# Probability-value products that stream 64 columns of one head in place of 128 columns of two

## The edit

The streamed operand is the 64 value columns of the turn's own head, where it was the aligned 128 columns that hold the head and its neighbour. The result occupies columns 0 to 63 of the PSUM row, and VectorE reads it from there. The stationary operand and the number of products stay.

```diff
-                        v0 -= v0 % P
                         js = (4,) if t is None else range(5)
                         for j in js:
-                            val = tm[:, 0, v0:v0 + P] if t is None else \
-                                cv[:, v0:v0 + P] if j == 4 else tm[:, 1 + j, v0:v0 + P]
-                            mm = pe.matmul(lp[1][:, f % 2, 0:P], pts[:, f % 2, j * P:(j + 1) * P], val,
+                            val = tm[:, 0, v0:v0 + HD] if t is None else \
+                                cv[:, v0:v0 + HD] if j == 4 else tm[:, 1 + j, v0:v0 + HD]
+                            mm = pe.matmul(lp[1][:, f % 2, 0:HD], pts[:, f % 2, j * P:(j + 1) * P], val,
                                            start=(j == js[0]), stop=(j == 4))
...
-                        o = (h // 2 if kind == "swa" else h) % 2 * HD
                         ve.wait_ge(pv_done, 1 + f0 + f + 1)
                         own.wait()
                         where = 0 if t is None else tile + t
-                        ve.tensor_scalar(otm[:, where, col:col + 64], lp[1][:, f % 2, o:o + HD], rv[:, q:q + 1], None, ALU.mult)\
+                        ve.tensor_scalar(otm[:, where, col:col + 64], lp[1][:, f % 2, 0:HD], rv[:, q:q + 1], None, ALU.mult)\
                             .then_inc(o_out, 1)
```

## What the kernel has to compute

```python
# context tokens (dense_attn), latent tokens (na_latent, swa_latent)
o = jnp.einsum('bhgqk,bkhd->bqhgd', p.astype(v.dtype), v)
o = (jnp.einsum('brnhqk,brnkhd->brnqhd', p[..., :kk], vg)
     + jnp.einsum('brnhqk,bkhd->brnqhd', p[..., kk:], cv))
# differential attention: two softmax maps, one product
a = p[:, :, 0] - lam * p[:, :, 1]
return jnp.einsum('bhqk,bkhd->bqhd', a.astype(v.dtype), v)
```

## Baseline

| | |
|---|---|
| median of 3 runs | 2949.17 us (2943.51 to 2962.62) |
| span of the profiled execution | 2935.3 us |
| PE busy / weight loads busy | 2626.5 / 2380.8 us |
| DVE / ACT / POOL busy | 984.1 / 574.5 / 1223.0 us |
| L506 on PE, busy (816 matmuls with `tm` + 192 with `cv`) | 139.3 us for the 816 |
| L506, share of the chain that ended last | 5% |
| L491, share of the chain that ended last | 5% |

### One profiled run, no edit

How to read it: one execution, slowest core, us unless ns; L and a number is a source line. 1 busy time by engine, 2 the same in 40 slices (tenths; PEclk the granted TensorE clock), 3 DMA queues, 4 the chain that set the end, 5 groups by cost and what they waited for, 6 DMA issues and landing times.

```text
span 2935.3 us, 42778 instructions
## 1 busy us (share of the span) xinstructions
PE 2626.5 (89%) x16100; PEld 2380.8 (81%) x16100; DVE 984.1 (34%) x1545; ACT 574.5 (20%) x936; POOL 1223.0 (42%) x500
## 2 busy tenths in 40 slices
PE   6998996888888899999979999968888898999998
PEld 5985675777778799999969766667777787999998
DVE  4024455444445411111230254554444453111112
ACT  3103444111111211001020143431111112100000
POOL 1531003443444466566525300034434444665663
PEclk8997898989889999999989978978888899999999
DMA  5221011222221122222332211112222211221232
GB/s 202 72 74 51 29 62 40 81 81 96 80 80 57 57 71 82 69 71 75 115 106 79 79 42 36 46 56 81 89 83 85 82 54 57 72 88 63 71 107 102
DMA packets 60511, 222.09 MB, mean 76 GB/s; under 512 B 6800, under 2 KB 8464, under 8 KB 60048
## 3 DMA queue, kind: packets, MB, share of 16 engines
q1 hardware_dynamic: 60432, 221.12, 22.4%
HBM read 217.16 MB, written 3.93 MB: 75 GB/s over the span
## 4 chain that ended last, share of the span: by engine, by line
PE 81%; DVE 12%; issue 3%; ACT 2%; DMA 1%; DVEq 0%; SPq 0%; ACTq 0%
PE lp L415 59%; DVE small_lo L1075 5%; PE lp L506 5%; PE ss L491 5%; PE ss L444 3%; DVE tmp L1089 2%; PE lp L518 2%; DMA small<-ada 1%; DVE tmp L1085 1%; PE lp L536 1%; PE ss L492 1%; PE lp L582 1%; DVE mg L864 1%; PE ss L487 1%; PE ss L576 0%
## 5 line engine op out<-in xcount | busy, mean ns | idle before, releaser
L415 PEld LDWEIGHTS lp<-H,wr 128*128 128x128 f32 x9792 | 1516.9, 196 | 98.6 <-DVE H L877 41.6
L415 PE MATMUL lp<-H,wr 128*128 128x320 f32 x9792 | 1534.2, 318 | 69.8 <-DVE H L877 39.7
L375 POOL TENSOR_TENSOR wr<-wst,con 128x1024 fp32r<-128x1024 f32 (+2 forms) x236 | 497.5, 2108 | 1229.7 <-PE lp L415 1063.8
L377 POOL TENSOR_TENSOR wr<-wst,wr 128x1024 fp32r<-128x1024 f32 (+2 forms) x236 | 690.0, 2924 | 18.5
L415 PE MATMUL lp<-G,wr 128*128 128x320 f32 x2112 | 310.4, 308 | 0.0
L415 PEld LDWEIGHTS lp<-G,wr 128*128 128x128 f32 x2112 | 309.9, 188 | 0.0
L1075 DVE TENSOR_TENSOR small_lo<-small,small_hi 128x1024 fp32r<-128x1024 f32 x64 | 208.6, 3260 | 4.4 <-ACT small_hi L796 1.9
L1138 DVE TENSOR_TENSOR tmp<-lp,tmp 128x640 f32<-128x640 f32 x44 | 36.3, 825 | 495.8 <-PE lp L415 495.8
L444 PE MATMUL ss<-small_hi,cds 128*4 128x512 f32 x128 | 65.0, 508 | 139.4 <-DVE small_lo L1075 139.0
L805 ACT ACTIVATE tmp<-lp,vc 128x640 f32<-128x640 f32 x64 | 50.9, 795 | 587.2 <-PE lp L415 587.1
L1085 DVE TENSOR_TENSOR tmp<-lp,tmp 128x640 f32<-128x640 f32 x48 | 39.6, 825 | 374.6 <-PE lp L415 374.6
(11 more groups left out here) (139 smaller groups left out, 1880.1 us busy)
## 6 DMA issues: line engine op xcount, KB each, us to landing
wst<-wff SPq DMA_DIRECT2D x88, 512.0 KB, 3.3
wst<-wgu SPq DMA_DIRECT2D x64, 640.0 KB, 4.5
small<-adb SPq DMA_DIRECT2D x64, 512.0 KB, 3.3
wst<-win SPq DMA_DIRECT2D x36, 512.0 KB, 3.3
bt<-bias SPq DMA_DIRECT2D x40, 320.0 KB, 3.2
adae<-ada SPq DMA_DIRECT2D x12, 1024.0 KB, 6.2
wst<-wfa SPq DMA_DIRECT2D x16, 768.0 KB, 4.3
wst<-wfb SPq DMA_DIRECT2D x16, 640.0 KB, 3.8
```

Source lines behind the costliest of these rows:

```text
L375: pool.tensor_tensor(wr[:, s, 0, 0:w], wst[:, s, 0:w], con[:, C_ONE:C_ONE + 1].to_broadcast([P, w]), ALU.mult).then_inc(w_hi[s], 1)
L377: pool.tensor_tensor(wr[:, s, 1, 0:w], wst[:, s, 0:w], wr[:, s, 0, 0:w].bitcast(F32), ALU.subtract).then_inc(w_lo[s], 1)
L415: mm = pe.matmul(out[:, h, 0:TH], w[wi], act[:, ai, k, h * TH:(h + 1) * TH], start=first and i == 0, stop=last and i == 2)
```

## Timing with the edit

The change makes the kernel slower: 3186.64 us (median of 4 runs, 3183.19 to 3190.86) against 2953.28 us for the kernel before (4 runs, one more than above), a ratio of 1.08 (95% interval 1.075 to 1.085).

A forecast was written before the change was run, and what follows sets the result against it. The prediction took TensorE to bound the kernel in its 96 latent turns, 3.13 us apart; savings of 2 to 11 us off 2949.17 us, put at 4 us, gave 2945 us, range 2922 to 2968.

The forecast's parts named there:

- TensorE bounds the latent turns, and the weight loads set the pace of the probability-value group, so halving its columns saves next to nothing: 96 latent turns: ten weight loads stay and hide 128 columns almost wholly, so 64 columns save 0.03 to 0.10 us a turn.
- The sum therefore is 2 to 11 us off: Whole kernel: 1.5 to 10 us from 96 latent turns plus about 1 us from 24 context turns, off 2949.17 us.
- The clock as the way to slower, 20 of 96 turns, 2997 us, chance 0.10: Latent turns: fewer columns lower the clock, 20 turns some 2.6 us longer, about 2997 us; slower by over 1%, chance 0.10.
- the row that the forecast took for it: Profile row of the gappy context stretch, granted clock 0.61 against 0.99 in a full one, cited for the clock falling.

## Review

### Why the prediction was wrong

The main cause of the outcome is TensorE's granted clock. The latent attention consists of 96 turns: for one head and 128 tokens, the scores, the probability-value group (five products, recorded as ten matmuls, each with a weight load) and the transposes. In this stage of both layers the clock was 0.50 from end to end, where it had been 0.89 and 0.91, and the stage grew from 196.2 to 321.2 us and from 195.0 to 321.6 us: 252 us, with the whole profiled execution 246.6 us longer.

The forecast was 2945 us, within 2922 to 2968; it measured 3186.64 us. Point by point:

- *TensorE bounds the latent turns, and the weight loads set the pace of the probability-value group, so halving its columns saves next to nothing.* Right, also in size. The forecast had 0.03 to 0.10 us a turn. With a dense stretch of matmuls placed ahead of narrow turns to bring the clock up, the ten matmuls of 64 columns took 1.26 us, where those of 128 had taken 1.31 us at the same clock: 0.05 us, some 5 us over 96 turns. The weight loads set that floor: in the traces the matmuls of such a group, each with its load, start 0.11 us after one another, with 128 and with 64 columns, and also with a single column, as in a run that added six such matmuls a turn to the kernel before. The Trainium skill, "TensorE: Matmul & The Clock Gate", section on LDWEIGHTS, says that a load's time goes by its columns and not by its rows; the trace before agrees, with a median of 184 ns for the loads of 64 and 32 rows at the first scores (L491) and 192 ns for those of 128 rows at the products (L506).
- *The sum therefore is 2 to 11 us off.* This is the step that failed. The sum priced columns as time and put the clock at nothing; measured, the clock cost the two latent stages 252 us. Streaming columns hidden behind loads cost no time, but they kept the array at work, and the granted clock went by that. Taking them away left TensorE as busy in the trace as before (313.96 of 321.20 us, against 187.62 of 196.20) with less done inside it.
- *The clock as the way to slower, 20 of 96 turns, 2997 us, chance 0.10.* The mechanism was right, and both its size and its chance were far too small: all 96 turns ran at the lower level. 64 of them grew by 2.69 us (3.13 to 5.82; the forecast had 2.6) and the 32 differential ones, which the forecast had also taken for turns of 3.13 us, by 3.89 us (4.55 to 8.44), 297 us in all; the kernel before had already lost an estimated 39 us of that, by its clock of 0.89 and 0.91 (0.11 x 196.2 + 0.09 x 195.0), which leaves 258 us, beside the 252 measured. The warning stood in the trace before: at 340.4 us the clock had fallen after 20 us of matmuls without a gap, in differential turns, whose scores work over 32 rows. So a fall in this stage needed no idle time, and the row that the forecast took for it was of a stretch in which TensorE waits.

What shows that the array's work is behind it, and not the width as such: with 96 columns the clock was 0.79 in the first layer's latent stage and 0.72 in the second's, and the kernel took 2992.5 us, between the two. With 128 columns kept and the products contracted over 64 of 128 keys, the clock fell to 0.56 and 0.64 and the kernel took 3083.8 us, although a part of the turns had become shorter. With 64 columns kept and the scores contracted over 128 partitions in place of 64 or 32, the clock went to 0.95 and 0.96 and the kernel took 2875.6 us (most of that gain through shorter turns, see below). So rows count as well as columns. It fits that in the kernel before and in the experiments all 31 falls of the clock in these stages that had no idle time ahead came right behind scores over 32 rows. After a dense stretch had raised the clock, four narrow turns kept it and the next lost it, without idle time; all of them had scores over 32 rows, so this does not show what narrow turns with 64-row scores would do.

The trace and the Trainium skill differ on one point. The Trainium skill, "TensorE: Matmul & The Clock Gate", Part 1 on the clock gate, says that the gate follows how busy TensorE has been, and its practical advice is to leave no idle gaps. Here TensorE was 98% busy for 321 us and the clock did not rise; the measurement decides, and busy time as the trace records it is not what is followed.

What stays open is how the work is counted. With the columns and rows of before, but 384 of a turn's columns in one of its five products and 64 in each of the others, the clock was only 0.61 and the kernel took 3154.3 us; with six weight loads a turn added to the kernel before, which makes the turn longer still (3.80 against 3.50 us at the higher clock), it was 0.77. A plain sum of rows times columns over a turn, or over its time, does not put these two in order. Open too is whether the 128-row scores act by their rows alone: summing over neighbouring heads changes the probabilities as well, and no run filled the added rows with zeros, which would keep the scores as they were.

### What to carry to other kernels

Streamed columns that hide behind weight loads were all but free in time here (0.05 of 1.31 us a turn), and taking them away cost the clock: before trimming a matmul that is not the bound, look at the granted clock of its stage, and above all for drops without an idle gap, which are a sign that the stage barely holds its clock. Matmuls over 64 or 32 of the 128 rows, such as the scores of small heads, held it less well here than their busy share tells. After such a change compare an untouched line first: here the scores going from 1.05 to 2.00 us said at once that the clock had changed and not the product.

### What the runs showed of the hardware that was not expected

- Going from matmuls over 64 or 32 rows to matmuls over 128 and back costs time. With the scores widened to 128 rows, at the higher clock, the two score matmuls of 512 columns took 0.86 in place of 1.05 us and the ten 64-column product matmuls 1.06 in place of 1.26 us, 0.38 us less a turn with no column and no load taken away. The time sits at the changes: the first matmul over another number of rows starts 0.20 us after the last one before it, where 0.11 us lie between 128-row matmuls of 128 columns or fewer. Against the kernel before at the same clock a turn took 2.70 in place of 3.13 us and a differential one 3.83 in place of 4.55, so 64 x 0.43 + 32 x 0.72 = 51 us is most of that kernel's lead (2875.6 against 2943.9 us).
- Matmuls on different halves of the partitions run at the same time. Products on partitions 0 to 63 started at 278.16 us while scores on partitions 64 to 127, begun at 277.30 us for 1.22 us, were still streaming, and such a turn took 4.56 us at the lower clock (278.51 to 283.07 us, in the chain of waits), where one without the overlap took 5.82. The Trainium skill, "TensorE: Matmul & The Clock Gate", its closing table, says that small-K matmuls on distinct row groups run concurrently; the trace agrees.
